# Squares summed over the blocks by VectorE ahead of one product, and the block-sparse queries as products of 512 columns, in a hybrid attention and PEER layer on eight cores

## The chip, the cores and the metric

The kernel runs on all 8 cores of one Trainium2 chip, as one program on each. The metric is the device time of the slowest core in microseconds (us); lower is better. Each core has TensorE (matmul and weight load), VectorE, ScalarE, GpSimd and SyncE; each works through its own list in order, and they meet at semaphores. The transfers from HBM run on 16 DMA engines for each core. SyncE issues the loads of the weights, GpSimd the gathers, ScalarE one small load.

## The reference

One decoder layer for 256 tokens of width 1024, all in float32:

```python
mod = silu(c) @ w_ada + b_ada                 # six vectors: shift, scale, gate, twice
h = rmsnorm(x, g_mix) * (1 + sc_a) + sh_a
z = h @ w_in                                  # c_q 768, c_kv 256, k_rope 32, mq 512, mk 512, mv 512
y = concat(mla(c_q, c_kv, k_rope), moba(mq, mk, mv)) @ w_out
x = x + gt_a * y
h = rmsnorm(x, g_ffn) * (1 + sc_f) + sh_f
x = x + gt_f * peer_ffn(h)                    # 8 heads x top 16 of 128^2 experts, gathered
return rmsnorm(x, g_final)
```

`rmsnorm` divides by the root of the mean of the squares over the 1024 features. `mq` are the queries of the 8 block-sparse (MoBA) heads of 64 features each; with 256 tokens there is one block, so their attention is plain causal attention with a bias. `rope` turns the MLA queries and keys by angles that come from the positions.

## The kernel before, in words

**Split.** Each core owns 32 of the 256 tokens (`OWN`). Keys and values are computed for all tokens on every core, queries and all that follows only for the own 32. A row of 1024 features of 32 tokens is kept as four quarters of partitions (`quarter(j)` is partitions 32j to 32j+31), each with 256 columns.

**Layout at the start.** `XT` is x transposed: 128 partitions, `KD` = 8 blocks of features, 256 tokens. `SQ` has its squares (ScalarE, line 418). TensorE sums them over the partitions with a matrix of ones, eight products that add up in bank 2 (line 835). ScalarE takes the root (line 420) and VectorE the reciprocal (line 583) and multiplies `XT` by it (line 584). `s_xsq`, `s_xss` and `s_xrt` hand these on.

**The modulation.** `w_ada` is 24 loads of 1 MB (`load_ada(m)`, line 322), each two blocks of features of one of the six vectors. They go through a ring of five buffers (`ADA`, and `EARLY_ADA` or `LATE_ADA`). `modulation(v)` (line 821) multiplies each block in four quarter products and raises `s_used`; the load m from the fifth on waits until the buffer's two blocks are used. m = 0 to 7 are the vectors `SC_A` and `SH_A`; m = 8 to 23 come later, the first of them only once `s_zq` and `s_uq` are up, since `LATE_ADA` lies over `W_Q`. The tail of SyncE's list is: `KEYS` (waits for `s_uq`), m = 8 to 19, four loads of `W_PQ`, m = 20 to 23, the output.

**TensorE's order.** Rows of gains, `SC_A` blocks 0 and 1, the sum of squares, the mask and the own rows of x (lines 839, 842), the rest of `SC_A`, `SH_A`, then the keys' latents (line 868), `k_rope`, the MoBA keys (line 886), the own queries from `W_Q` (lines 906 and 909), MLA keys (line 916) with the small transposes between (lines 925, 928), scores, `W_UQ` (line 950, raises `s_uq`), values with `GT_A` between them (lines 959, 821), probabilities, `SC_F`, the output projection (line 1021), `SH_F`, the PEER keys, `GT_F`, and the sum over gathered experts (line 1081).

**The own queries.** For each of 8 blocks of features, three products of 256 columns (`c_q`) go to quarters 0 to 2 of bank 6, and four of 128 columns (`mq`) to quarters 0 to 3 of bank 7. ScalarE copies bank 7 to `MQ` (line 447) and then squares bank 6 (line 448); VectorE copies bank 6 (line 634). One transpose of 128 x 128 (line 925) turns `MQ`; ScalarE spreads it into `QM`.

**VectorE's order at the start.** Selector rows, `SAME`, eleven instructions for the angles (lines 562 to 573, the last raises `s_ang`, for which ScalarE's sine waits), the mask, `XO`, the reciprocal and the product over `XT`, then the gains and shifts.

Of the kernel before, what the change touches and what calls it, by code (L numbers as in the profile page):

```python
# [21 lines left out]
ALU = mybir.AluOpType  # L22
ACT = mybir.ActivationFunctionType
AX = mybir.AxisListType

P = 128
CORES = 8
T = 256
TT = T // P
OWN = T // CORES  # L30
Q4 = P // OWN
D = 1024
KD = D // P
DQ = D // Q4
HALVES = DQ // P
EPS = 1e-6
Q_LORA, KV_LORA = 768, 256
# [77 lines left out]
def build(nc, const, bias, xT, w_ada, w_ckv, w_mk, w_q, w_mv, w_uq, w_ukv, w_out,  # L115
# [3 lines left out]
    def place(name, at, shape, dt=F32):  # L119

        return nc.alloc_sbuf_tensor_at(name, shape, dt, offset=base + 4 * at)
# [11 lines left out]
    W_Q = place("W_Q", 11264, [P, KD, Q_LORA + HEADS * HDIM])  # L133
    LATE_ADA = place("LATE_ADA", 11264, [P, RING - RING_OWN, PAIR * D])
    S = place("S", 15360, [P, GROUPS, T])
    PT = place("PT", 16384, [P, GROUPS, TT, P])
    VN = place("VN", 17408, [P, TT, HEADS * HDIM])
    VM = place("VM", 18432, [P, TT, HEADS * HDIM])
# [10 lines left out]
    SQ = place("SQ", 27648, [P, KD, T])  # L149
    ANG = place("ANG", 29696, [P, 2, T])  # L150
    SQ2 = place("SQ2", 30208, [P, CKV, T])
    RS = place("RS", 30720, [P, T])
    RSK = place("RSK", 30976, [P, T])
    MROW = place("MROW", 31232, [P, 2, DQ])
# [4 lines left out]
    XT = place("XT", 41984, [P, KD, T])  # L159
# [12 lines left out]
    at = [45056]  # L172
# [10 lines left out]
    IDENT = CONST[:, C_IDENT:C_IDENT + P]  # L183
# [3 lines left out]
    MASK = put("MASK", [P, T])[:]  # L187
# [3 lines left out]
    ONES = put("ONES", [P, P])  # L191
# [5 lines left out]
    GTA = put("GTA", [P, DQ])  # L197
    GAIN2 = put("GAIN2", [P, DQ])

    MQ = place("MQ", at[0], [P, P])  # L200
    GTF = put("GTF", [P, DQ])
    XO = put("XO", [P, DQ])
    CQR = place("CQR", at[0], [P, DQ])
# [48 lines left out]
    def quarter(j):  # L252
        return slice(j * OWN, (j + 1) * OWN)

    with ExitStack() as ctx:
        PS = ctx.enter_context(nc.psum_tensor("PS", [P, 8, 512], F32))

        def sem(name):
            return ctx.enter_context(nc.semaphore(name))
# [11 lines left out]
        s_same, s_maskr, s_xor, s_wkr = (sem(n) for n in ("s_same", "s_maskr", "s_xor", "s_wkr"))  # L271

        s_silu, s_silur, s_selv, s_ones, s_used, s_grow, s_growc = (
            sem(n) for n in ("s_silu", "s_silur", "s_selv", "s_ones", "s_used", "s_grow", "s_growc"))
        s_xsq, s_xss, s_xrt, s_mrow, s_mcol, s_gain, s_shift, s_hd, s_ha = (
            sem(n) for n in ("s_xsq", "s_xss", "s_xrt", "s_mrow", "s_mcol", "s_gain", "s_shift", "s_hd", "s_ha"))
        s_ang, s_trig, s_trigo, s_trqt, s_trq = (sem(n) for n in ("s_ang", "s_trig", "s_trigo", "s_trqt", "s_trq"))

        s_ckv, s_ckvsq, s_ckvss, s_ckvrt, s_ckvn, s_kr, s_krt, s_mk, s_km = (
# [1 line left out]
        s_zq, s_mqr, s_mqt, s_qm, s_cqsq, s_cqr, s_cqt, s_cqn, s_cqss, s_cqrt = (  # L281
            sem(n) for n in ("s_zq", "s_mqr", "s_mqt", "s_qm", "s_cqsq", "s_cqr", "s_cqt", "s_cqn", "s_cqss", "s_cqrt"))
# [118 lines left out]
        def _(act):  # L401
# [42 lines left out]


            act.wait_ge(s_zq, 1)
            nc.scalar.copy(MQ[:], PS[:, 7, 0:P]).then_inc(s_mqr, 1)
            A(CQR[0:CQP, :], PS[0:CQP, 6, 0:DQ], ACT.Square, accum_out=STAT[0:CQP, 0, 0:1]).then_inc(s_cqsq, 1)

            def into_blocks(to, bank, ready):  # L450
# [53 lines left out]
            for a in range(HALVES):  # L504
                ins = nc.scalar.copy(H2R[:, a], H2T[:, a, :].rearrange("p (j t) -> p j t", t=OWN).unsqueeze(2)
                                     .broadcast_to([P, Q4, Q4, OWN]))
# [29 lines left out]
        def _(dve):  # L536
            V = nc.vector
            done = [0]

            def step(ins):  # L540

                ins.then_inc(s_dve, 1)
                done[0] += 1
                dve.wait_ge(s_dve, done[0])


            n = VECTORS * Q4
# [9 lines left out]
             .then_inc(s_same, 1)  # L557


            r = slice(0, 2 * ROPE)  # L560
            a, b = ANG[r, 0, :], ANG[r, 1, :]
            step(V.tensor_copy(b, SMALL[R_POS:R_POS + 2 * ROPE, :].bitcast(I32)))
# [8 lines left out]
            a, b = ANG[r, 0, :], ANG[r, 1, :]  # L571
            step(V.scalar_tensor_tensor(out=b, in0=a, scalar=-1.0, in1=a, op0=ALU.mult, op1=ALU.max))
            V.tensor_scalar(a, b, -1.0, HALF_PI, ALU.mult, ALU.add).then_inc(s_ang, 1)


            dve.wait_ge(s_maskr, 1)
            V.tensor_copy(MASK, PS[:, 7, 0:T])
            dve.wait_ge(s_xor, 1)
            V.tensor_copy(XO[:], PS[:, 6, 0:DQ])


            dve.wait_ge(s_xrt, 1)
            step(V.reciprocal(RS[:], RS[:]))
            step(V.tensor_tensor(XT[:], XT[:], RS[:].unsqueeze(1).broadcast_to([P, KD, T]), ALU.mult))


            def column(v):
# [78 lines left out]
            for twice in range(2):  # L666
                ins = V.tensor_tensor(QRR[:, :, twice, :], ROT[:, 0], ROT[:, 1], ALU.add)
            ins.then_inc(s_qr, 1)
            dve.wait_ge(s_qt, 1)
            for h in range(2):  # L670
                ins = V.tensor_copy(QRD[0:2 * ROPE, :, :, h, :],
                                    PS[0:2 * ROPE, 1, h * P:(h + 1) * P].rearrange("p (g q t) -> p g q t", q=2, t=OWN))
# [59 lines left out]
            for h in range(PER):  # L732
# [3 lines left out]
                for v, i, scores, left in sides:  # L736
                    ins = V.max(v[:, 0:TOP], scores)
                step(ins)
                for v, i, scores, left in sides:
                    ins = V.match_replace(left, v[:, 0:TOP], scores, LOWEST)  # L740
                step(ins)
                for v, i, scores, left in sides:
                    V.max(v[:, TOP:TOPK], left)
                    ins = V.max_index(i[:, 0:TOP], v[:, 0:TOP], scores)
                step(ins)
                for v, i, scores, left in sides:
                    ins = V.max_index(i[:, TOP:TOPK], v[:, TOP:TOPK], left)
# [28 lines left out]
            for b in range(BATCHES):  # L776
# [3 lines left out]
                c = slice(BATCH * b, BATCH * (b + 1))  # L780
# [19 lines left out]
        def _(pe):  # L800
            mm = nc.tensor.matmul
            transpose = nc.tensor.transpose
# [24 lines left out]
            for a, v in enumerate((G_FFN, G_FINAL)):  # L827
                ins = select_row(v, PS[:, 3, a * DQ:(a + 1) * DQ], True)
# [1 line left out]
            pe.wait_ge(s_silur, 1)  # L830
            modulation(SC_A, range(2))
            pe.wait_ge(s_ones, 1)
            for k in range(KD):
                pe.wait_ge(s_xsq, k + 1)
                ins = mm(PS[:, 2, 0:T], ONES[:], SQ[:, k, :], start=(k == 0), stop=(k == KD - 1))  # L835
            ins.then_inc(s_xss, 1)

            pe.wait_ge(s_same, 1)
            mm(PS[:, 7, 0:T], SAME[R_MASK:R_MASK + OWN, :], SMALL[R_MASK:R_MASK + OWN, :], start=True, stop=True).then_inc(s_maskr, 1)
            for k in range(KD):  # L840
                j, a = divmod(k, HALVES)
                ins = mm(PS[quarter(j), 6, a * P:(a + 1) * P], XT[:, k, 0:OWN], IDENT, start=True, stop=True)
# [19 lines left out]
            for i in range(CKV):  # L862
                for k in range(KD):
                    if i == 0:
                        h_ready(k)
                    if i == 0 and k == 0:
                        pe.wait_ge(s_xrt, 1)
                    ins = mm(PS[:, 2, i * T:(i + 1) * T], W_C[:, k, i * P:(i + 1) * P], XT[:, k, :],  # L868
                             start=(k == 0), stop=(k == KD - 1))
# [3 lines left out]
            for k in range(KD):  # L873
                ins = mm(PS[0:2 * ROPE, 3, 0:T], W_KR[:, k].rearrange("p two d -> p (two d)"), XT[:, k, :],
                         start=(k == 0), stop=(k == KD - 1))
# [18 lines left out]
            for i in range(CKV):  # L894
                ins = mm(PS[:, 3, T:2 * T], ONES[:], SQ2[:, i, :], start=(i == 0), stop=(i == CKV - 1))
# [5 lines left out]
            for k in range(KD):  # L901
                if k % 4 == 0:
                    pe.wait_ge(s_wq[k // 4], 16)
                own = XT[:, k, 0:OWN]
                for j in range(CQ_QUARTERS):
                    mm(PS[quarter(j), 6, 0:DQ], own, W_Q[:, k, j * DQ:(j + 1) * DQ], start=(k == 0), stop=(k == KD - 1))
                for j in range(Q4):
                    c = slice(Q_LORA + j * P, Q_LORA + (j + 1) * P)
                    ins = mm(PS[quarter(j), 7, 0:P], own, W_Q[:, k, c], start=(k == 0), stop=(k == KD - 1))
            ins.then_inc(s_zq, 1)  # L910


# [9 lines left out]
            mla_keys(0)  # L922
            pe.wait_ge(s_trq, 1)
            pe.wait_ge(s_mqr, 1)
            transpose(PS[:, 1, 0:P], MQ[:], IDENT).then_inc(s_mqt, 1)
            pe.wait_ge(s_cqr, 1)
            for a in range(HALVES):
                ins = transpose(PS[:, 3, a * CQP:(a + 1) * CQP], CQR[0:CQP, a * P:(a + 1) * P], IDENT[0:CQP, 0:CQP])
# [18 lines left out]
            for k in range(CQ):  # L947
                a, j = k % HALVES, k // HALVES
# [235 lines left out]
```

## Time and profile before

| | |
|---|---|
| Time, median of 3 runs | 262.83 us (262.11 to 263.81) |
| Time of the profiled execution | 260.9 us |
| Its span, slowest core (core 4) | 259.1 us; all cores 258.0 to 259.1 |
| TensorE matmul, weight load | 159.9 us (62%), 88.7 us (34%) |
| VectorE, ScalarE, GpSimd | 92.4 us (36%), 33.8 us (13%), 39.7 us (15%) |
| DMA | 83.53 MB, 322 GB/s over the span |
| Chain that ended last | DMA 50%, TensorE 35%, VectorE 6%, issue 3% |

The span is from the first to the last instruction of the slowest core; the profiled execution's time is 1.8 us more than its span. Busy time of an engine is the time in which it had at least one instruction under way. The chain is followed back from the last instruction: at each step to what released it.

### The profile page before, as it was taken

How to read it: one execution, taken by the hardware profiler on the slowest of the kernel's cores; microseconds unless marked ns; L12 is line 12 of the kernel's file. 1: busy time of each engine (PE TensorE's matmuls, PEld its weight loads, DVE VectorE, ACT ScalarE, POOL GpSimd, SP SyncE). 2: the span in 40 equal slices, each digit the busy share in tenths (PEclk: the TensorE clock that was granted, in tenths of full speed). 3: DMA queues.
4: the chain of work that ended last, by engine and by line, in shares of the span. 5: the costliest groups of instructions: out<-in, count | busy, mean ns of one | idle time of the engine just before them, and what ended most of it. 6: DMA issues, size and time to landing. Idle time of an engine off the chain costs nothing.

```text
span 259.1 us, 3294 instructions; the slowest of 8 cores (258.0 to 259.1 us)
## 1 busy us (share of the span) xinstructions
PE 159.9 (62%) x1381; PEld 88.7 (34%) x1381; DVE 92.4 (36%) x239; ACT 33.8 (13%) x78; POOL 39.7 (15%) x62
## 2 busy tenths in 40 slices
PE   0698659999999989979567960233240505050852
PEld 0364228688774422345245520101020202020421
DVE  0618020041022020023007999544343434354623
ACT  1603021200151210130010202000000000000020
POOL 2000010000000000000000473060614232633000
PEclk9999658999999988999955575575557555556595
DMA  7999999999999999999999999999999999999960
GB/s 204 307 325 319 354 336 359 341 326 356 324 363 326 333 336 357 335 312 316 329 341 352 349 358 320 345 339 344 340 352 341 334 320 338 344 341 317 320 222 20
DMA packets 11535, 83.53 MB, mean 322 GB/s; under 512 B 1280, under 2 KB 1536, under 8 KB 2816
## 3 DMA queue, kind: packets, MB, share of 16 engines
q1 hardware_dynamic: 6192, 49.55, 56.6%
q0 software_dynamic: 5184, 33.56, 38.0%
q8 instruction: 11, 0.18, 0.3%
q10 hardware_dynamic: 144, 0.21, 0.3%
q14 instruction: 4, 0.03, 0.0%
HBM read 83.18 MB, written 0.13 MB: 322 GB/s over the span
## 4 chain that ended last, share of the span: by engine, by line
DMA 50%; PE 35%; DVE 6%; issue 3%; POOL 2%; SPq 1%; POOLq 1%; ACT 1%; DVEq 0%
DMA G<-uv_tab,EXPERT 24%; DMA G<-uv_tab,HALF_ROW 7%; DMA W_C<-w_ckv 6%; DMA LATE_ADA<-w_ada 6%; PE PS L886 5%; DMA W_PQ<-w_pq 5%; PE PS L821 4%; PE PS L1081 4%; PE PS L868 3%; PE PS L959 3%; DMA CONST<-const 3%; PE PS L835 2%; POOL G L386 2%; DVE G L779 1%; PE PS L1021 1%
## 5 line engine op out<-in xcount | busy, mean ns | idle before, releaser
L1081 PE MATMUL PS<-G,WSEL 128*32 128x256 f32 x256 | 28.4, 609 | 67.2 <-DVE WSEL L785 64.8
L779 DVE CUSTOM_DVE_ANT_0 G<-G,PS 128x1024 f32<-128x1024 f32 x32 | 39.0, 1221 | 43.7 <-DMA G<-uv_tab,EXPERT 41.6
L386 POOL DMA_INDIRECT G<-uv_tab,EXPERT x28 | 28.5, 1019 | 120.8 <-DVE EXPERT L726 74.1
L1081 PEld LDWEIGHTS PS<-G,WSEL 128*32 128x32 f32 x256 | 10.3, 161 | 84.8 <-DVE WSEL L785 71.2
L821 PE MATMUL PS<-ADA,SILUR 128*32 128x256 f32 x240 | 20.7, 482 | 4.2 <-DMA ADA<-w_ada 4.2
L959 PE MATMUL PS<-W_MV,XT 128*128 128x512 f32 x32 | 17.2, 655 | 0.0
L886 PE MATMUL PS<-XT,W_MK 128*128 128x256 f32 x64 | 14.2, 381 | 0.0
L821 PEld LDWEIGHTS PS<-ADA,SILUR 128*32 128x32 f32 x240 | 8.0, 131 | 16.1 <-issue 8.7
L523 ACT ACTIVATE GE<-DOT 128x4 f32<-128x4 f32 x8 | 1.6, 205 | 88.4 <-DVE DOT L779 88.4
L886 PEld LDWEIGHTS PS<-XT,W_MK 128*128 128x128 f32 x64 | 12.1, 190 | 1.7
L808 PE MATMUL PS<-CONST,SELV 32*128 32x256 f32 x16 | 6.9, 548 | 9.1 <-DVE SELV L550 9.1
L821 PE MATMUL PS<-LATE_ADA,SILUR 128*32 128x256 f32 x112 | 8.9, 426 | 5.7 <-DMA LATE_ADA<-w_ada 5.7
L1044 PE MATMUL PS<-W_PQ,H2T 128*32 128x128 f32 x128 | 7.7, 421 | 2.7 <-DMA W_PQ<-w_pq 2.7
L868 PE MATMUL PS<-XT,W_C 128*128 128x256 f32 x32 | 8.6, 435 | 0.8 <-DMA W_C<-w_ckv 0.8
L395 POOL DMA_INDIRECT G<-uv_tab,HALF_ROW x8 | 8.0, 1004 | 6.9 <-PE PS L1081 4.8
L959 PEld LDWEIGHTS PS<-W_MV,XT 128*128 128x128 f32 x32 | 5.6, 197 | 7.0 <-issue 6.9
L868 PEld LDWEIGHTS PS<-XT,W_C 128*128 128x128 f32 x32 | 7.1, 224 | 2.4 <-DMA W_C<-w_ckv 1.2
L808 PEld LDWEIGHTS PS<-CONST,SELV 32*128 32x128 f32 x16 | 3.5, 250 | 11.1 <-DVE SELV L550 9.1
L1044 PEld LDWEIGHTS PS<-W_PQ,H2T 128*32 128x32 f32 x128 | 5.7, 168 | 4.4 <-DMA W_PQ<-w_pq 2.1
L821 PEld LDWEIGHTS PS<-LATE_ADA,SILUR 128*32 128x32 f32 x112 | 3.1, 114 | 12.0 <-DMA LATE_ADA<-w_ada 7.5
L681 DVE COPY PT<-PS 128x512 f32<-128x512 f32 x1 | 0.7, 692 | 16.4 <-PE PS L997 16.4
L372 POOL COPY W_KR<-W_C 128x256 f32<-128x256 f32 x1 | 0.6, 552 | 36.1 <-DMA W_C<-w_ckv 36.1
(212 smaller groups left out, 187.8 us busy)
## 6 DMA issues: line engine op xcount, KB each, us to landing
ADA<-w_ada SPq DMA_DIRECT2D x15, 1024.0 KB, 13.6
LATE_ADA<-w_ada SPq DMA_DIRECT2D x7, 1024.0 KB, 10.7
W_Q<-w_q SPq DMA_DIRECT2D x2, 2560.0 KB, 31.4
W_OUT<-w_out SPq DMA_DIRECT2D x2, 2048.0 KB, 27.7
W_PQ<-w_pq SPq DMA_DIRECT2D x4, 1024.0 KB, 13.6
W_UQ<-w_uq SPq DMA_DIRECT2D x1, 2304.0 KB, 43.4
EARLY_ADA<-w_ada SPq DMA_DIRECT2D x2, 1024.0 KB, 21.0
W_MK<-w_mk SPq DMA_DIRECT2D x2, 1024.0 KB, 19.5
```

The lines of the kernel that those rows point to most:

```text
L386: pool.indirect_dma_start(G[:, slot, :], None, uv_tab, bass.IndirectOffsetOnAxis(ap=EXPERT[:, pick:pick + 1], axis=0), bounds_check=EXPERT ...
L395: pool.indirect_dma_start(G[:, slot, half * D:(half + 1) * D], None, uv_tab.rearrange("e (two d) -> (e two) d", two=2), bass.IndirectOffse ...
L779: V.tensor_tensor_reduce(g, g, hrep, 1.0, 0.0, ALU.mult, ALU.add, DOT[:, pick:pick + 1]).then_inc(s_dot, 1)
L808: return mm(o, SELV[r, v * Q4:(v + 1) * Q4, :].rearrange("p j t -> p (j t)"), SMALL[r, :], start=True, stop=stop)
L821: ins = mm(PS[quarter(j), ADA_BANK[v], 0:DQ], SILUR[:, k, :], ada_tile(m)[:, side * D + j * DQ:side * D + (j + 1) * DQ], start=False, stop ...
L835: ins = mm(PS[:, 2, 0:T], ONES[:], SQ[:, k, :], start=(k == 0), stop=(k == KD - 1))
L868: ins = mm(PS[:, 2, i * T:(i + 1) * T], W_C[:, k, i * P:(i + 1) * P], XT[:, k, :], start=(k == 0), stop=(k == KD - 1))
L886: ins = mm(PS[:, 4 + i // 2, i % 2 * T:(i % 2 + 1) * T], W_MK[:, i, k, :], XT[:, k, :], start=(k == 0), stop=(k == KD - 1))
L959: ins = mm(PS[:, bank, :], XT[:, k, n * P:(n + 1) * P], W_MV[:, k, :], start=(k == 0), stop=(k == KD - 1))
L1021: ins = mm(PS[quarter(j), 5, 0:DQ], OT[:, a, quarter(q)], W_OUT[:, k, j * DQ:(j + 1) * DQ], start=(k == 0), stop=(k == KD - 1))
L1044: ins = mm(PS[quarter(s), 6, c], H2T[:, a, quarter(j)], W_PQ[:, h, k, s * P:(s + 1) * P], start=(k == 0), stop=(k == KD - 1))
L1081: ins = mm(PS[quarter(j), 4, 0:DQ], WSEL[:, b % 2, r, :], g[:, j * DQ:(j + 1) * DQ], start=(pick == 0), stop=(pick == SLOTS - 1))
```

## The change

It does four things. VectorE adds the eight blocks of `SQ` into `SQS` in one reduction, and TensorE makes one product with the ones, of `SQS`, in place of eight. VectorE's instructions for the mask, `XO`, the reciprocal and the product over `XT` come ahead of the eleven for the angles. The `mq` product is one of 512 columns, into partitions 0 to 31 of bank 7, in place of four of 128 columns into four quarters. `MQ` is then 32 partitions by 512 columns, lies elsewhere, and four transposes of 32 x 128 bring it to where the one transpose of 128 x 128 did.

```diff
@@ -133,6 +133,7 @@
     S = place("S", 15360, [P, GROUPS, T])
+    MQ = place("MQ", 15360, [P, Q4 * P])
...
@@ -149,6 +150,7 @@
     SQ2 = place("SQ2", 30208, [P, CKV, T])
+    SQS = place("SQS", 30208, [P, T])
...
@@ -197,7 +199,6 @@
-    MQ = place("MQ", at[0], [P, P])
...
@@ -444,7 +445,7 @@
             act.wait_ge(s_zq, 1)
-            nc.scalar.copy(MQ[:], PS[:, 7, 0:P]).then_inc(s_mqr, 1)
+            nc.scalar.copy(MQ[0:OWN, :], PS[0:OWN, 7, :]).then_inc(s_mqr, 1)
...
@@ -557,6 +558,21 @@
+            dve.wait_ge(s_xsq, KD)
+            V.tensor_reduce(SQS[:], SQ[:].rearrange("p k t -> p t k"), AX.X, ALU.add).then_inc(s_xsqs, 1)
+
+            dve.wait_ge(s_maskr, 1)
+            V.tensor_copy(MASK, PS[:, 7, 0:T])
+            dve.wait_ge(s_xor, 1)
+            V.tensor_copy(XO[:], PS[:, 6, 0:DQ])
+
+            dve.wait_ge(s_xrt, 1)
+            step(V.reciprocal(RS[:], RS[:]))
+            step(V.tensor_tensor(XT[:], XT[:], RS[:].unsqueeze(1).broadcast_to([P, KD, T]), ALU.mult))
+
             r = slice(0, 2 * ROPE)
             a, b = ANG[r, 0, :], ANG[r, 1, :]
...
@@ -571,17 +587,6 @@
             V.tensor_scalar(a, b, -1.0, HALF_PI, ALU.mult, ALU.add).then_inc(s_ang, 1)
-
-            dve.wait_ge(s_maskr, 1)
-            V.tensor_copy(MASK, PS[:, 7, 0:T])
-            dve.wait_ge(s_xor, 1)
-            V.tensor_copy(XO[:], PS[:, 6, 0:DQ])
-
-            dve.wait_ge(s_xrt, 1)
-            step(V.reciprocal(RS[:], RS[:]))
-            step(V.tensor_tensor(XT[:], XT[:], RS[:].unsqueeze(1).broadcast_to([P, KD, T]), ALU.mult))
...
@@ -830,10 +835,8 @@
             pe.wait_ge(s_ones, 1)
-            for k in range(KD):
-                pe.wait_ge(s_xsq, k + 1)
-                ins = mm(PS[:, 2, 0:T], ONES[:], SQ[:, k, :], start=(k == 0), stop=(k == KD - 1))
-            ins.then_inc(s_xss, 1)
+            pe.wait_ge(s_xsqs, 1)
+            mm(PS[:, 2, 0:T], ONES[:], SQS[:], start=True, stop=True).then_inc(s_xss, 1)
...
@@ -904,9 +907,7 @@
                 for j in range(CQ_QUARTERS):
                     mm(PS[quarter(j), 6, 0:DQ], own, W_Q[:, k, j * DQ:(j + 1) * DQ], start=(k == 0), stop=(k == KD - 1))
-                for j in range(Q4):
-                    c = slice(Q_LORA + j * P, Q_LORA + (j + 1) * P)
-                    ins = mm(PS[quarter(j), 7, 0:P], own, W_Q[:, k, c], start=(k == 0), stop=(k == KD - 1))
+                ins = mm(PS[0:OWN, 7, :], own, W_Q[:, k, Q_LORA:], start=(k == 0), stop=(k == KD - 1))
             ins.then_inc(s_zq, 1)
...
@@ -922,7 +923,9 @@
             pe.wait_ge(s_mqr, 1)
-            transpose(PS[:, 1, 0:P], MQ[:], IDENT).then_inc(s_mqt, 1)
+            for j in range(Q4):
+                ins = transpose(PS[:, 1, quarter(j)], MQ[0:OWN, j * P:(j + 1) * P], IDENT[0:OWN, 0:OWN])
+            ins.then_inc(s_mqt, 1)
```

## Rows read from the trace of the kernel before

**Rows 1.** The page, part 2: the span in 40 slices of 6.5 us.
```profile
PEclk9999658999999988999955575575557555556595
DMA  7999999999999999999999999999999999999960
GB/s 204 307 325 319 354 336 359 341 326 356 324 363 326 333 336 357 335 312 316 329 341 352 349 358 320 345 339 344 340 352 341 334 320 338 344 341 317 320 222 20
```

**Rows 2.** The page, parts 3 and 6: DMA queues (packets, MB), issues (KB each).
```profile
q1 hardware_dynamic: 6192, 49.55, 56.6%
...
q10 hardware_dynamic: 144, 0.21, 0.3%
...
ADA<-w_ada SPq DMA_DIRECT2D x15, 1024.0 KB, 13.6
...
W_PQ<-w_pq SPq DMA_DIRECT2D x4, 1024.0 KB, 13.6
```

**Rows 3.** The chain in order of time: start, length in us, what.
```profile
22.49 15.45 DMA W_C<-w_ckv
...
121.83 12.24 DMA W_PQ<-w_pq
```

**Rows 4.** Timeline, 8 to 35 us: start, us, engine, line, xcount, idle before.
```profile
8.44 2.54 ACT L418 ACTIVATE SQ<-XT 128x256 f32<-128x256 f32 x8
...
13.63 0.28 DVE L573 TENSOR_SCALAR ANG<-ANG 32x256 f32<-32x256 f32 x1
...
13.78 5.35 PE L835 MATMUL PS<-SQ,ONES 128*128 128x256 f32 x16
...
28.38 1.94 PE L821 MATMUL PS<-ADA,SILUR 128*32 128x256 f32 x16 [2.90 <-DMA ADA<-w_ada]
```

**Rows 5.** Line 649, a reduction: durations in ns, first and last start.
```profile
L649 DVE TENSOR_REDUCE NMAX<-S x2: 686/686/686, 77.8 to 92.2; 128x2 f32<-128x512 f32 x2
```

**Rows 6.** Lines 906 and 909, the own queries, each by its line.
```profile
L906 PE MATMUL PS<-W_Q,XT x48: 379/379/403, 65.3 to 70.1; 128*32 128x256 f32 x48
...
L909 PE MATMUL PS<-W_Q,XT x64: 272/273/297, 65.3 to 70.4; 128*32 128x128 f32 x64
```

**Rows 7.** Timeline, 65 to 86 us: the own queries, what follows, and products of 512 columns.
```profile
65.28 0.42 PE L906 MATMUL PS<-W_Q,XT 128*32 128x256 f32 x3
...
70.75 0.27 ACT L447 COPY MQ<-PS 128x128 f32<-128x128 f32 x1 [4.78 <-PE PS L909]
...
71.48 0.42 DVE L634 COPY CQR<-PS 96x256 f32<-96x256 f32 x1 [10.09 <-ACT CQR L448]
...
78.93 7.13 PE L959 MATMUL PS<-W_MV,XT 128*128 128x512 f32 x16
```

**Rows 8.** Timeline, core 4: a ScalarE copy of 512 columns, and TensorE at 94 us.
```profile
19.54 0.58 ACT L422 COPY GROWS<-PS 128x512 f32<-128x512 f32 x1
...
94.23 0.64 PE L821 MATMUL PS<-LATE_ADA,SILUR 128*32 128x256 f32 x8 [1.27 <-DMA LATE_ADA<-w_ada]
```

**Rows 9.** Stretches: window, length, busy of PE, PEld, DVE, ACT, POOL, clock, DMA share, GB/s; core 4.
```profile
97.00:99.00 2.00, 2.00 (x6) 0.50 (x2) 0.00 (x0) 0.00 (x0) 0.00 (x0) 0.50 1.05 373
...
0.00:114.20 114.20, 96.51 (x695) 58.17 (x699) 23.40 (x52) 25.00 (x55) 3.10 (x26) 0.93 0.98 330
...
60.00:114.00 54.00, 51.77 (x426) 28.23 (x427) 7.37 (x19) 12.05 (x31) 0.52 (x1) 0.97 0.99 342
```

**Rows 10.** The same view, core 0.
```profile
93.00:95.00 2.00, 2.00 (x13) 0.72 (x12) 1.17 (x2) 0.77 (x3) 0.00 (x0) 1.00 0.99 344
```

**Rows 11.** SyncE's issues: load m = 17 on core 4.
```profile
114.24 0.33 SPq L322 DMA_DIRECT2D ADA<-w_ada  x1
```

**Rows 12.** SyncE's issues: load m = 17 on core 0.
```profile
112.60 0.33 SPq L322 DMA_DIRECT2D ADA<-w_ada  x1
```

**Rows 13.** SyncE's issues: load m = 17 on core 3.
```profile
111.61 0.33 SPq L322 DMA_DIRECT2D ADA<-w_ada  x1
```

**Rows 14.** Cores: from the first to the last instruction, granted TensorE clock.
```profile
core 3: 258.0 us, clock 0.759
```

More of the change, by code:

```diff
@@ L274, in build @@
             sem(n) for n in ("s_silu", "s_silur", "s_selv", "s_ones", "s_used", "s_grow", "s_growc"))
-        s_xsq, s_xss, s_xrt, s_mrow, s_mcol, s_gain, s_shift, s_hd, s_ha = (
-            sem(n) for n in ("s_xsq", "s_xss", "s_xrt", "s_mrow", "s_mcol", "s_gain", "s_shift", "s_hd", "s_ha"))
+        s_xsq, s_xsqs, s_xss, s_xrt, s_mrow, s_mcol, s_gain, s_shift, s_hd, s_ha = (
+            sem(n) for n in ("s_xsq", "s_xsqs", "s_xss", "s_xrt", "s_mrow", "s_mcol", "s_gain", "s_shift", "s_hd", "s_ha"))
         s_ang, s_trig, s_trigo, s_trqt, s_trq = (sem(n) for n in ("s_ang", "s_trig", "s_trigo", "s_trqt", "s_trq"))
```

## The prediction, as put on record before the changed kernel was seen

> **What bounds the kernel now.** I read the page's 40 slices first. The DMA line is 9 from the second slice to the 38th, and the rate lies near 340 GB/s almost throughout [rows 1]: the bytes set the time, unless the queue runs dry. So an instruction saved on an engine is worth something only if it makes a transfer be issued before the queue is empty, and one added costs something only if it makes it come after. The chain in order of time says the same: it alternates between waits for transfers (`W_C` lands at 22.49 + 15.45 = 37.94, `W_PQ` at 134.07) [rows 3] and stretches of TensorE. The longest is from 38 to 79 us, where the only wait for a transfer in TensorE's waits is that for `W_C` at its start; after 79 us it meets one wait of 1.27 us for `LATE_ADA` on core 4 at 94.23 [rows 8] and none on core 0, where TensorE is busy through that stretch [rows 10]. Then I looked for where the queue is thin. Up to 114.20 us core 4 moved 114.2 x 0.330 = 37.7 MB [rows 9]. SyncE's queue carries 49.55 MB in all; without what is issued at or after load m = 17 (seven loads of `w_ada` and four of `W_PQ`, 1.049 MB each, and 0.13 MB of output) it is 37.9 MB [rows 2], and with the small loads outside that queue about 38.2. So when m = 17 is issued at 114.24 [rows 11] some 0.5 MB is left, 1.5 us at 342 GB/s [rows 9]: the queue would be empty at 115.7. That issue waits for TensorE (`s_used`, the ring of five). The two slices there, 110 to 123 us, are low at 312 and 316 GB/s [rows 1]. That is the point at which lateness of TensorE becomes time.
>
> **The sum of squares.** Removed: seven of eight products of line 835. The eight take 13.78 to 19.13, 5.35 us, 0.67 each [rows 4]. Added: one VectorE reduction of 2048 elements. The nearest row is 512 elements in 0.686 us [rows 5]; in proportion 2.7 us. That row reads neighbours, here the elements are 256 apart; I bound it by 2.1 us (one part of the row's time being fixed) below and twice 2.7 above. ScalarE ends the squares at 8.44 + 2.54 = 10.98 [rows 4], so the sum is there at 13.7 (16.5 at worst), just when TensorE is free for it (13.78). `s_xss` comes at about 14.5 instead of 19.13: TensorE, ScalarE's root and VectorE's product over `XT` are 4.6 us earlier. Queued behind the new wait on VectorE are only the mask, `XO` and the reciprocal, all of which waited until after 19 us before. On TensorE the rest of `SC_A` stands behind `s_xsqs`; it needs loads that land one every 3 us.
>
> What it buys: nothing. TensorE next waits for the fifth load of the ring (2.90 us before 28.38) [rows 4], and line 868 starts on the landing of `W_C` at 37.94 [rows 3]. Loads m = 6, 7 and `W_C` are issued some 4 us earlier, but behind the same bytes; the DMA is already full then [rows 1]. Cover: those waits. If it were gone, up to 4.6 us would be gained (the second rival).
>
> **Angles later.** They end at 13.91 now [rows 4]. VectorE's work began after 8, so all eleven cost less than 5.9 us. Behind the product over `XT`, which ends near 20, they end by 26. Waiting for them: ScalarE's sine, and behind it on ScalarE the scaling of `XT`, which waits for the shift near 37 anyway; `TRIGO` comes after that, and SyncE's `W_OUT` waits for `s_trig` but also for `s_ckvn` near 58. The first `MROW` copy is needed only near 30. Cost 0, with 10 us of cover.
>
> **The own queries.** This is the term that counts. Before, all products into different quarters run beside each other: the first product of 256 columns and those of 128 start within 0.03 us, and 112 records (48 + 64) [rows 6] take 65.28 to about 70.7 (the copy that waits for them starts at 70.75) [rows 7], 5.4 us. Price of columns: eight products of 512 take 7.13 us, 0.87 each, 0.43 for 256 and 0.22 for 128 [rows 7]. A quarter's stream before is 8 x (0.43 + 0.22) = 5.2 us, which agrees with 5.4; so quarters are the unit. After, the product of 512 columns runs in quarter 0 alone, behind the `c_q` product of that quarter: 8 x (0.43 + 0.87) = 10.4 us. Cost **+5.2 us** of TensorE. Ends: 0, if the whole were bound by the number of records, which fall from 112 to 64; +5.4 if nothing overlaps. I take 5.2, because the stream reproduces the row.
>
> The Trainium skill, page "TensorE: Matmul & The Clock Gate", Part 2, has TensorE's sequencer spend about 62 ns on each matmul when it is decoded in software. By that rule the loop before would be 112 x 62 ns = 6.9 us, and the change would cost 3.5 us instead of 5.2, the sum below being 1.7 lower; the row shows 5.4 us for them, 48 ns each, so I go by the columns.
>
> **The copy and the transposes.** ScalarE's copy of `MQ` grows from 0.27 us [rows 7] to the 0.58 of another of 512 columns [rows 8]: +0.31, and line 448 and VectorE's copy (line 634, [rows 7]) behind it are later by that; TensorE waits for that copy, so +0.3. Four transposes in place of one fit into this wait; uncovered they cost at most 0.4. `MQ` now lies in `S` and `W_Q`'s place, which is free between them. Sum on TensorE up to `s_uq` and all behind it: 5.2 + 0.3 = **+5.5 us**.
>
> **From TensorE to the time.** `KEYS` and m = 8 go from 79 to 84.6 us, when 0.5 to 1 MB is still queued: nearly dry, little lost, and what is lost there is not lost twice. At 94 us core 4 loses its wait of 1.27 us, and with it perhaps the fall of the clock to 0.5 that followed (97 to 99 us) [rows 9], some 1.5 us; core 0 had neither [rows 10] and carries the whole 5.5. Load m = 17 moves from 112.60 [rows 12] to 118.1 on core 0, and to between 117 and 118.5 on core 4. The queue is empty at 115.7. With 0.8 us until data flows (an estimate: the first slice of the span is 0.7 busy, so 1.9 us pass from the first instruction [rows 1]) the DMA engines stand still 118.1 + 0.8 - 115.7 = 3.2 us. Loads 17 and 18 last 2.1 MB / 0.342 = 6.1 us and m = 19 comes 6.3 us after 17: +0.2. Of the thin stretch before, 13 us at 8% below 342 GB/s is 1 us, and half of that is now part of the gap: -0.5. Sum **+2.9 us**. Everything behind (the landings of `W_PQ`, the experts, the gathers) shifts with it. Ends: 0, if the bytes are regained later, and +5.5.
>
> A check from the cores: core 3 issues m = 17 at 111.61, 2.63 us before core 4 [rows 11, 13], and is done at 258.0 [rows 14] against the span of 259.1: 0.4 us of time for each us of lateness. Past the empty point it should go to 1; by the slope alone 5.5 would be +2.3.
>
> The profiled execution is 260.9 us, so 263.8 after; it lies 1.9 below the median of 262.83. On the median: **265.7 us**.
>
> **Rivals.**
> 1. *The lost bytes are regained.* After a gap the DMA runs faster than 342 GB/s until it has caught up. Against it: no 54 us of the trace are above 342 [rows 9]; for it: single slices of 356 to 364 [rows 1], and the slope of 0.4. Time 262.8 to 264.3. The Trainium skill, page "DMA: Bandwidth & Descriptors", Specifications, puts a core's share of HBM at about 358 GB/s; at that rate 130 us could take back 6 us, a result of 262.8, but no long stretch here shows it.
> 2. *The saving at the start arrives (not slower).* If `W_C` and m = 7 land earlier because they are issued 4 us earlier, line 868 starts up to 4 us earlier and TensorE is late by only 1.5 us at m = 17: 114.1 on core 0, before the queue is empty. It decides once the shift of line 868 passes 2.5 us. Against it: the DMA share is full there. Time 262.8, down to 261.5 if the dip of the clock goes too.
> 3. *The clock falls in the query loop.* One quarter at work could count as little activity; from 130 to 150 us the clock is 0.5 while TensorE works in short products most of the time [rows 1]. Against it: it stays full in short products from 111 to 123. At half clock the half of the loop costs 5 more and all behind it: 270 to 272.
>
> **Chances.** Forecast 0.54 (264.6 to 267), rival 1 0.19, rival 2 0.12, rival 3 0.12, something else that makes it faster 0.03. Range: leaving out most of rival 3 and the lower part of rival 2: 262.4 to 268.5. A measurement tells about 1%, 2.6 us, from no change. Slower by more: 0.7 of the forecast and rival 3, 0.50. Faster by more: 0.05. Within: 0.45.
>
> **What would show it.** Line 835 with two records near 13.8; line 868 still at 38; the query loop 10.4 us long at full clock, `s_uq` 5.5 us later; m = 17 issued near 118 with a low DMA share from 115 to 119; the rest shifted alike. Wrong: a query loop of under 8 us, line 868 before 36, or a DMA share that stays full around 116 us.

## The result, and the profile after

The changed kernel takes 266.7 us in the median, the kernel before, beside it on the same chip, 262.8 us: +3.9 us. The ratio is 1.0142 (95% interval 1.0108 to 1.0176), which is +3.7 us. These medians and all ratios leave out executions in a slower state of the chip, one of five after and two of five before (with them the medians are 266.97 and 263.81 us), and of the profiled executions only that of e1 below is in it, by its core 0 alone, so that the means of e1 are those of its other seven cores. The profiled execution of the changed kernel took 267.46 us, its span is 265.7 us on core 6. The page, part 2, of the changed kernel (40 slices of 6.6 us; beside it [rows 1]):

```profile
PEclk9999757999999999999955575575555575556595
DMA  6999999989999899997999999999999999999960
GB/s 156 303 350 323 353 319 357 351 314 356 338 353 326 241 295 343 333 340 247 324 308 347 336 339 338 328 348 333 342 350 334 352 332 315 343 347 310 313 220 20
```

There are two holes in the DMA line where there was none: the slices of 241 and 295 GB/s (86 to 100 us) and the one of 247 (120 to 126 us). The first is the one that the prediction had called "nearly dry, little lost".

**The start.** The chain of waits of the changed kernel in order of time (start, length in us, what):

```profile
11.94 3.67 DVE SQS L562
...
15.75 1.19 PE PS L839 x2
...
22.94 15.55 DMA W_C<-w_ckv
39.19 9.29 PE PS L871 x32
...
125.65 14.07 DMA W_PQ<-w_pq
```

and the timeline of the same stretch, with the idle time ahead of each group in brackets:

```profile
16.98 0.47 ACT L421 ACTIVATE RS<-PS,CONST 128x256 f32<-128x256 f32 x1 [3.77 <-PE PS L839]
...
21.34 2.29 DVE L573 TENSOR_TENSOR XT<-XT,RS 128x2048 f32<-128x2048 f32 x1
...
27.50 0.28 DVE L589 TENSOR_SCALAR ANG<-ANG 32x256 f32<-32x256 f32 x1
```

The reduction takes 3.67 us, and one product of 1.19 stands where eight took 5.35 [rows 4]. Still the chain goes on with the same wait for `W_C` as before [rows 3]. The line that waits for it (868, now 871) starts at 38.3 us in the mean over the eight cores in both kernels. The saving at the start is real and ends in that wait.

**The own queries.** Lines 909 and 910 of the changed kernel, each by its line (durations in ns, first and last start), then the timeline behind them:

```profile
L909 PE MATMUL PS<-W_Q,XT x48: 378/379/404, 67.1 to 76.4; 128*32 128x256 f32 x48
```
```profile
L910 PE MATMUL PS<-W_Q,XT x16: 592/592/593, 67.5 to 77.0; 128*32 128x512 f32 x16
```
```profile
77.63 0.57 ACT L448 COPY MQ<-PS 32x512 f32<-32x512 f32 x1 [9.85 <-PE PS L910]
...
78.58 0.43 PE L927 MATMUL PS<-CONST,MQ 32*128 32x32 f32 x4
```

The copy starts at 77.63, so the loop takes 10.5 us (67.09 to 77.6), where [rows 6, 7] show 5.4. The copy of 512 columns takes 0.57; the four transposes are done in 0.43, before the next ones can start (they wait for VectorE's `CQR` until 79.11).

**Where it becomes time.** Stretches of core 6 (columns as in [rows 9]):

```profile
67.00:77.60 10.60, 10.60 (x66) 3.78 (x65) 0.00 (x0) 0.58 (x1) 0.00 (x0) 1.00 0.99 338
86.00:88.00 2.00, 2.00 (x13) 0.93 (x6) 1.21 (x6) 0.76 (x4) 0.00 (x0) 1.00 0.48 156
88.00:90.00 2.00, 2.00 (x6) 0.90 (x5) 0.00 (x0) 0.00 (x0) 0.00 (x0) 1.00 0.74 211
...
118.00:120.00 2.00, 1.70 (x30) 0.72 (x18) 0.26 (x1) 0.00 (x0) 0.00 (x0) 1.00 0.53 217
120.00:122.00 2.00, 1.78 (x36) 1.10 (x40) 0.16 (x1) 0.00 (x0) 0.00 (x0) 1.00 0.52 160
...
160.00:250.00 90.00, 25.68 (x228) 9.87 (x232) 43.37 (x94) 3.29 (x11) 29.42 (x30) 0.56 0.99 335
```

During the loop TensorE is at its full clock (1.00) and the DMA is full. The holes come later, each right behind an issue on SyncE's queue that waited for TensorE: `KEYS` (and m = 8 to 10 behind it), and load m = 17, here on core 6.

```profile
86.25 0.33 SPq L351 DMA_DIRECT2D KEYS<-keys  x1
...
118.53 0.33 SPq L323 DMA_DIRECT2D ADA<-w_ada  x1
```

The eight cores of the changed kernel, sorted by when `KEYS` is issued, with what the DMA moved around the two issues:

| Core | `KEYS` issued (us) | GB/s, 80 to 98 us | m = 17 issued (us) | GB/s, 110 to 130 us | Span (us) |
|---|---|---|---|---|---|
| 3 | 83.53 | 334 | 115.81 | 293 | 261.4 |
| 1 | 84.61 | 335 | 116.88 | 298 | 261.7 |
| 4 | 84.79 | 324 | 117.07 | 303 | 261.3 |
| 5 | 85.05 | 322 | 117.33 | 295 | 262.6 |
| 7 | 85.47 | 325 | 117.75 | 299 | 262.9 |
| 2 | 85.97 | 317 | 118.25 | 292 | 262.4 |
| 6 | 86.25 | 289 | 118.53 | 306 | 265.7 |
| 0 | 86.34 | 291 | 118.62 | 310 | 264.1 |
| Mean; before | 85.25; 79.9 | 317; 337 | 117.5; 112.8 | 299.5; 328 | 262.8; 258.5 |

The queue runs empty at about 86 us: from 80 to 98 us a core that issues at 84.6 has lost nothing, one at 86.3 has lost 18 x (337 - 290) / 337 = 2.5 us. Between them it is no clean step (322 GB/s at 85.05), and the early cores seem to gain from the late ones. From 88 to 92 us core 0, then core 1:

```profile
88.00:92.00 4.00, 4.00 (x11) 1.81 (x10) 0.00 (x0) 0.00 (x0) 0.00 (x0) 1.00 0.97 287
88.00:92.00 4.00, 4.00 (x13) 1.99 (x12) 0.03 (x1) 0.35 (x1) 0.00 (x0) 1.00 1.02 415
```

Core 1 had a dip of its own from 86 to 88 us (297 GB/s) and makes up for it at 415; cores 3 and 7 do the same at 402 and 406. So for a few us, while others stand still, a core can run well above its usual rate. The mean of the cores reaches only 352 GB/s from 90 to 92 us (341 before): most of the loss stays.

Those who lost there lose a little less at the second hole. The means, each against 337 or 336 GB/s: 18 x 20 / 337 = 1.1 us at the first, 20 x 28.25 / 336 = 1.7 at the second, and 0.4 from 98 to 110 us (341 before, 330 now). The second hole has two parts, one behind m = 17 (198 GB/s in the mean from 118 to 120 us) and a smaller one behind m = 19, which waits for TensorE in the same way (270 from 124 to 126 us).

The whole account is bytes moved by 160 us, in the mean over the cores: 52.90 MB before, 51.54 after. The 1.36 MB missing are worth 4.1 us at the 335 GB/s that both kernels hold from 160 to 250 us (336.2 before, 335.9 after); measured were 3.7 to 3.9. Of the 4.1 us, 3.2 are the three terms above, 0.3 were lost before 80 us and 0.6 from 130 to 160 us.

### The profile page after: what moved, and what is told of

It reads as the page before. It is cut to its first block, busy times and chain, and to the rows that moved or that the text cites. A ratio compares the mean times of both kernels' runs of the same rounds, so it can differ in the third digit from the quotient of the medians.

```text
span 265.7 us, 3176 instructions; the slowest of 8 cores (261.3 to 265.7 us)
## 1 busy us (share of the span) xinstructions
PE 163.4 (62%) x1322; PEld 86.2 (32%) x1322; DVE 96.0 (36%) x240; ACT 34.1 (13%) x78; POOL 39.5 (15%) x62
## 4 chain that ended last, share of the span: by engine, by line
DMA 45%; PE 39%; DVE 7%; issue 4%; POOL 2%; ACT 2%; POOLq 1%; SPq 0%; DVEq 0%
DMA G<-uv_tab,EXPERT 23%; DMA G<-uv_tab,HALF_ROW 7%; DMA W_C<-w_ckv 6%; PE PS L962 6%; DMA W_PQ<-w_pq 5%; PE PS L889 5%; PE PS L826 4%; PE PS L1084 4%; PE PS L871 3%; DMA CONST<-const 3%; PE PS L910 2%; PE PS L909 2%; POOL G L387 2%; DVE SQS L562 1%; DVE G L784 1%
## 5 line engine op out<-in xcount | busy, mean ns | idle before, releaser
L826 PE MATMUL PS<-ADA,SILUR 128*32 128x256 f32 x240 | 21.8, 505 | 5.6 <-DMA ADA<-w_ada 5.6
L962 PE MATMUL PS<-W_MV,XT 128*128 128x512 f32 x32 | 16.0, 619 | 0.0
L826 PE MATMUL PS<-LATE_ADA,SILUR 128*32 128x256 f32 x112 | 9.6, 457 | 6.9 <-DMA LATE_ADA<-w_ada 6.9
L871 PE MATMUL PS<-XT,W_C 128*128 128x256 f32 x32 | 9.3, 462 | 1.0 <-DMA W_C<-w_ckv 1.0
L910 PE MATMUL PS<-W_Q,XT 128*32 128x512 f32 x16 | 8.2, 592 | 0.0
L909 PE MATMUL PS<-W_Q,XT 128*32 128x256 f32 x48 | 8.1, 388 | 0.0
```

Of the source, the lines that this page charges most:

```text
L826: ins = mm(PS[quarter(j), ADA_BANK[v], 0:DQ], SILUR[:, k, :], ada_tile(m)[:, side * D + j * DQ:side * D + (j + 1) * DQ], start=False, stop ...
L910: ins = mm(PS[0:OWN, 7, :], own, W_Q[:, k, Q_LORA:], start=(k == 0), stop=(k == KD - 1))
L962: ins = mm(PS[:, bank, :], XT[:, k, n * P:(n + 1) * P], W_MV[:, k, :], start=(k == 0), stop=(k == KD - 1))
```

## Experiments

e1 to e4 ran on one chip, e5 to e8 on a second and e9 to e12 on a third, each time with the kernel before beside them. It took 266.25, 266.13 and 266.29 us there, 3.3 to 3.5 us more than on the chip of the result. "MB" is what a core's DMA had moved by 160 us in the profiled execution (mean of the cores).

| Kernel | Median (us) | Ratio to before | 95% interval | MB |
|---|---|---|---|---|
| e1 start alone | 266.31 | 0.9995 | 0.9969 to 1.0022 | 51.91 |
| e2 queries alone | 268.24 | 1.0083 | 1.0054 to 1.0112 | 51.00 |
| e3 other quarter | 266.12 | 1.0002 | 0.9983 to 1.0021 | 51.96 |
| e4 `W_PQ` early | 269.92 | 1.0138 | 1.0109 to 1.0167 | 50.62 |
| e5 changed kernel again | 268.05 | 1.0072 | 1.0045 to 1.0100 | 51.16 |
| e6 changed, ring earlier | 268.56 | 1.0090 | 1.0057 to 1.0124 | 51.00 |
| e7 before, loop twice | 268.54 | 1.0107 | 1.0072 to 1.0143 | 51.14 |
| e8 before, ring earlier | 266.67 | 1.0018 | 0.9997 to 1.0038 | 52.02 |
| e9 before, extra load | 269.34 | 1.0114 | 1.0085 to 1.0143 | 51.90 |
| e10 changed, extra load | 269.80 | 1.0130 | 1.0102 to 1.0157 | 51.70 |
| e11 changed kernel, third chip | 268.21 | 1.0074 | 1.0047 to 1.0102 | 50.92 |
| e12 changed, loop twice | 279.47 | 1.0493 | 1.0463 to 1.0523 | 47.36 |

### The two halves apart (e1, e2)

```diff
 # e1: the changed kernel with the old own queries, copy and single transpose
-                ins = mm(PS[0:OWN, 7, :], own, W_Q[:, k, Q_LORA:], ...)
+                for j in range(Q4): ins = mm(PS[quarter(j), 7, 0:P], own, W_Q[:, k, c], ...)
 # e2: the kernel before with the new ones; its eight products and its order of VectorE stay
```

> Only the start of the change: the reduction on VectorE, one product with the ones, the angles later; own queries as before. Theory (the start is covered by the loads, the queries cost everything): line 868's counterpart starts at the landing of W_C as before, 37 to 39 us by core; m = 17 is issued at 112 to 114 us; ratio to before 0.997 to 1.003. Rival (the start costs something by itself, through the reduction of 3.66 us or the later angles): ratio 1.005 or more. Rival (the start gains and the queries lose more than the whole): ratio 0.99 or less.

> Only the queries of the change (one product of 512 columns into quarter 0, four small transposes), start as before. Theory: the whole loss, ratio 1.011 to 1.018; the loop of the own queries 10.4 us long, two gaps in the DMA, near 86 and near 119 us. Rival (part of the loss comes from the start): ratio under 1.008.

The start alone is worth nothing (0.9995), as expected. The queries alone cost 0.83%, 1.9 us over e1, below the 1.1 to 1.8% that were expected. The whole change was not run on this chip; on the two others it costs 0.72 and 0.74% (e5, e11), no more than the queries alone cost here. So the loss is the loop's, and the saving at the start pays for none of it.

### The product in quarter 3 (e3)

```diff
-                ins = mm(PS[0:OWN, 7, :], own, W_Q[:, k, Q_LORA:], ...)
+                ins = mm(PS[P - OWN:P, 7, :], own, W_Q[:, k, Q_LORA:], ...)
```

The copy and the four transposes then read partitions 96 to 127. The `c_q` products use quarters 0 to 2.

> The changed kernel, but the product of 512 columns goes into quarter 3 (partitions 96 to 127), which the three c_q products leave free. The work and the number of instructions are those of the changed kernel. Theory (each quarter is a stream of its own, the longest decides): 8 x 0.87 = 7.0 us for the loop instead of 10.4, TensorE 3.4 us less late, m = 17 near 114.5; ratio to before 1.002 to 1.006. Rival (products are in order and one that is alone holds the others up, whatever its quarter): 10.4 us, ratio 1.014 as the change. Rival (records count): 5 us or less, ratio 1.000.

TensorE's timeline in e3 (core 2):

```profile
69.27 0.42 PE L909 MATMUL PS<-W_Q,XT 128*32 128x256 f32 x3
69.29 0.62 PE L910 MATMUL PS<-W_Q,XT 128*32 128x512 f32 x1
...
74.03 2.31 PE L910 MATMUL PS<-W_Q,XT 128*32 128x512 f32 x5
76.28 1.13 PE L917 MATMUL PS<-CKVN,W_UKV 128*128 128x256 f32 x4
```

The loop is 7.0 us (69.27 to 76.28), eight times 0.87: the longest quarter alone sets it. The products of 512 columns start 0.02 us behind the `c_q` ones, and at the end `c_q` is done while quarter 3 works off five records. So the 5.1 us by which the loop grew are not the price of fewer and wider products alone: 1.6 are (5.4 to 7.0), and 3.5 (7.0 to 10.5) come from putting them on a quarter that had work already. The time is that of the kernel before (1.0002); `KEYS` is issued at 82.7 us in the mean, ahead of the 86 us at which the queue runs empty, and m = 17 at 115.3, no later than in e1 (115.5; in e2 it is 118.3). The lateness fell into waits that TensorE has anyway: from 92 to 96 us core 2 is busy for all 4.00 us in e3 and for 1.98 in e1, and the clock that falls behind that wait (0.66 from 96 to 100 us in e1) stays at 1.00. The cost was less than expected (1.002 to 1.006), which fits a threshold and not a price for each us of TensorE.

### The same lateness by other work, and twice as much (e7, e12)

```diff
-            for k in range(KD):
+            for k in [*range(KD), *range(KD)]:
```

The loop of the own queries runs twice over the same data: in e7 in the kernel before (+5.2 us of TensorE), in e12 in the changed one (+10.4).

> The kernel before, with its whole loop of the own queries run twice (the second time over the first's result). It adds 5.2 us of TensorE in the same place and leaves ScalarE's copy and the transposes as they were. Theory (lateness of TensorE, by whatever work): ratio as the changed kernel and queries alone, 1.007 to 1.012. Rival (the 512 column product, the copy or the small transposes cost in another way): ratio under 1.004.

> The changed kernel with its loop of the own queries run twice: TensorE 10.4 us later again. Theory (past the empty point each us of lateness is a us of time): 10.4 us on top of the changed kernel, ratio 1.046 to 1.050. Rival (the DMA makes up for part of a gap, the rate behind it above the usual): under 8 us on top, ratio under 1.038.

Line 906 in e7 (core 4), twice the records of [rows 6] in the same form:

```profile
L906 PE MATMUL PS<-W_Q,XT x96: 379/379/403, 66.3 to 76.3; 128*32 128x256 f32 x96
```

e7 costs 1.07%, 2.4 us by the medians, as much as the changed kernel on that chip within the intervals, though none of the change is in it. So it is the lateness and not what the change writes or reads. e12 costs another 11.3 us over e11 for about 10.8 us of TensorE (`KEYS` at 97.0 instead of 86.2 in the mean). Behind the empty point each us costs about one. The page, part 2, of e12, and core 7 from 90 to 94 us, where nothing at all is moved while TensorE is busy:

```profile
GB/s 144 306 335 326 333 324 361 324 322 345 330 320 293 2 139 300 340 332 329 272 311 328 331 349 314 341 338 340 337 328 332 342 327 337 339 326 345 314 265 19
```
```profile
90.00:94.00 4.00, 3.86 (x23) 3.29 (x23) 0.94 (x3) 1.83 (x9) 0.00 (x0) 1.00 0.00 0
```

### Is it the empty queue, or TensorE behind it? (e9, e10, with e11)

```diff
                 load_ada(m)
+                if m == 16:
+                    sp.dma_start(EXTRA[:], w_ada[0]).then_inc(s_extra, 16)
```

1.05 MB that nobody reads are loaded ahead of m = 17 (the place for them, and the wait for them at the program's end, are left out above). Where the queue never empties they cost their 3.1 us; where it stands still they fill the hole.

> The kernel before with one more load of 1.05 MB, into a place that nobody reads, issued behind m = 16. Theory (before runs at what the bytes need): the bytes cost their transfer, 1.05 MB / 0.335 = 3.1 us, ratio 1.0117. Rival (before has slack in the DMA): 1.000 to 1.004.

> The changed kernel with the same further load in the same place, just ahead of the wait for m = 17. Theory (the loss is the standstill of the DMA while m = 17 is not issued): the bytes fall into the gap and cost less than in the kernel before, by as much as the change costs there. On a chip where the change costs 1.007: ratio to before 1.012 to 1.014, so 0.5% on top of the change, where the same bytes cost the kernel before 1.2%. Rival (the loss has another cause): it adds up, ratio 1.019.

> The changed kernel on the same chip as the two runs above, for their difference. Theory: 1.007 on a chip whose DMA is as slow as in the last runs, 1.014 on one like the first, where the queue runs empty earlier.

Core 7 from 112 to 126 us in e11, e10 and e9, in this order:

```profile
112.00:126.00 14.00, 12.63 (x217) 7.08 (x217) 2.83 (x7) 3.22 (x5) 0.00 (x0) 1.00 0.90 284
```
```profile
112.00:126.00 14.00, 12.63 (x212) 7.35 (x211) 2.84 (x8) 2.90 (x5) 0.00 (x0) 1.00 0.99 330
```
```profile
112.00:126.00 14.00, 11.28 (x216) 6.39 (x216) 3.26 (x10) 1.34 (x2) 0.00 (x0) 1.00 0.99 329
```

In the kernel before the load costs 3.05 us, all of its bytes. In the changed one it costs 1.6 (268.21 to 269.80), and the hole is gone (0.90 to 0.99, with TensorE's part of the stretch the same). About 1.5 us of standing DMA are filled, of the 1.9 that the change costs on this chip. Each of the three differences carries an interval of about 0.7 us to either side, so the 1.5 us is a size and no more; the traces say the same by the share. This is the most direct evidence that time goes in the second hole.

### Taking the first hole away (e5, e6, e8)

```diff
-                if m * PAIR == ADA_FIRST:
-                    sp.wait_ge(s_zq, 1)
...
+            for m in range(ADA_FIRST // PAIR, ADA_FIRST // PAIR + RING_OWN):
+                load_ada(m)
             sp.wait_ge(s_uq, 1)
             sp.dma_start(KEYS[:], keys).then_inc(s_keys, 16)
-            for m in range(ADA_FIRST // PAIR, 5 * KD // PAIR):
+            for m in range(ADA_FIRST // PAIR + RING_OWN, 5 * KD // PAIR):
                 load_ada(m)
...
```

The ring begins anew at m = 8, so that m = 8 to 10 no longer wait for the queries: e6 in the changed kernel, e8 in the kernel before. e5 is the changed kernel beside them.

> The changed kernel itself, beside the runs below. Theory (start costs nothing, queries cost all): the ratio of the queries-alone run, 1.008 (1.005 to 1.011), if the chips differ in how long TensorE had to wait for m = 8; 1.014 if the start adds the difference of 0.6%.

> The changed kernel with the ring begun anew at m = 8, so that m = 8, 9 and 10 go into the three buffers that are free and are issued right behind W_OUT, near 61 us, not behind s_uq. 3.1 MB more are queued when s_uq is late. TensorE as late as in the changed kernel. Theory (the last point at which the queue is empty decides, here m = 17): the gap near 87 us goes, the one near 119 us grows by as much, the ratio stays that of the changed kernel within 0.3%. Rival (each gap costs by itself): 2 to 3 us better than the changed kernel.

> The kernel before, with only the ring begun anew at m = 8 as above. m = 8 is queued ahead of KEYS and lands 1.5 us or more earlier; TensorE's wait for it and the fall of the clock to 0.5 behind it go, so m = 17 is issued 1.5 to 3 us earlier. Theory: the DMA stays full; ratio 0.990 to 0.998. Rival (the bytes alone set the end, the wait was covered): 0.999 to 1.001.

Core 4 in e6, then in e5:

```profile
84.00:92.00 8.00, 8.00 (x63) 4.18 (x63) 2.58 (x8) 1.32 (x5) 0.00 (x0) 1.00 0.97 323
118.00:122.00 4.00, 3.48 (x62) 1.88 (x58) 0.42 (x1) 0.00 (x0) 0.00 (x0) 1.00 0.61 178
```
```profile
84.00:92.00 8.00, 8.00 (x62) 4.14 (x63) 2.59 (x8) 1.27 (x5) 0.00 (x0) 1.00 0.97 324
118.00:122.00 4.00, 3.48 (x62) 1.88 (x58) 0.42 (x1) 0.00 (x0) 0.00 (x0) 1.00 0.75 289
```

Core 4 hardly has the first hole in either kernel. In the mean over the cores it is there in e5 and goes in e6: from 86 to 90 us the DMA moves 301 and then 328 GB/s, which is worth 0.3 us. The second hole is no smaller (303 and 300 GB/s in the mean from 110 to 130 us, on core 4 a share of 0.75 and then 0.61): what is issued earlier is also moved earlier, the second point is empty sooner, and TensorE reaches it no earlier. e6 (1.0090) and e5 (1.0072) can't be told apart. That excludes a gain of 2 to 3 us, but with a first hole of 0.3 us it can't show what such a hole costs by itself. On the chip of the result, where it is larger, no run takes it away; what it costs there is read from the bytes alone.

e8 shows the other side. It takes away TensorE's wait and its slower clock near 96 us, which e1 has in the same way as the kernel before. Core 4 in e8, then in e1:

```profile
92.00:96.00 4.00, 4.00 (x21) 1.84 (x19) 1.38 (x2) 0.53 (x3) 0.00 (x0) 1.00 1.04 346
96.00:100.00 4.00, 4.00 (x26) 1.17 (x22) 0.18 (x1) 0.56 (x3) 0.00 (x0) 1.00 0.95 322
...
112.00:126.00 14.00, 11.82 (x192) 6.55 (x181) 3.21 (x9) 0.46 (x2) 0.00 (x0) 1.00 1.00 333
```
```profile
92.00:96.00 4.00, 2.38 (x8) 1.12 (x7) 1.56 (x3) 1.09 (x4) 0.00 (x0) 1.00 0.99 314
96.00:100.00 4.00, 3.83 (x19) 1.16 (x20) 0.00 (x0) 0.00 (x0) 0.00 (x0) 0.63 1.00 340
112.00:126.00 14.00, 12.63 (x238) 7.24 (x235) 3.90 (x10) 2.62 (x5) 0.00 (x0) 1.00 1.00 330
```

TensorE's 1.6 us more of busy time in the first four us, and the full clock afterwards, buy nothing (1.0018): the DMA share from 112 to 126 us is 1.00 with and without them. Load m = 17 is issued at 114.2 us in the mean, 1.3 earlier than in e1 (which ran on another chip), and that buys nothing either. The expectation that it would be faster was wrong, and the rival, that bytes set the end, was right. Ahead of the empty point TensorE's time is free in both directions, as e3 shows for the other one.

### Filling the second hole with bytes that are needed (e4)

```diff
             for m in range(ADA_FIRST // PAIR, 5 * KD // PAIR):
                 load_ada(m)
-            for h in range(PER):
-                load_pq(h)
+                if m == 14:
+                    load_pq(0)
+            load_pq(1)
```

Half of `W_PQ` is loaded before the second hole instead of behind it.

> The changed kernel, with the first two of the four W_PQ loads issued behind m = 14 in place of behind m = 19, so that 2.1 MB more are queued when m = 17 is late. Same bytes, TensorE as late as in the changed kernel. Theory (lateness costs through the empty queue, at two places): the gap near 119 us goes, the one near 86 to 90 us stays; ratio to before 1.006 to 1.010. Rival (only the last gap counts, an earlier one is made up for): ratio 1.000 to 1.003. Rival (lateness of TensorE costs by itself, whatever the queue holds): ratio 1.014.

The page, part 2, of e4, core 3 in two stretches, and its chain:

```profile
GB/s 154 293 328 323 346 316 356 330 319 332 321 336 325 333 302 350 317 329 339 350 320 341 294 140 255 320 323 351 334 335 339 329 346 329 325 344 333 316 282 22
```
```profile
118.00:126.00 8.00, 6.18 (x106) 3.22 (x98) 1.71 (x5) 0.00 (x0) 0.00 (x0) 1.00 1.00 333
154.00:158.00 4.00, 4.00 (x66) 2.53 (x70) 3.72 (x15) 1.50 (x3) 1.15 (x1) 1.00 0.18 74
```
```profile
124.76 15.27 DMA LATE_ADA<-w_ada
```

The second hole is closed (1.00), and a third and larger one opens at 154 us (share 0.18): the modulation now waits until 140.0 for a load of `w_ada` that stands behind `W_PQ`, the routing comes later, and the gathers that should fill the DMA start late. The result is 1.0138, above the 1.006 to 1.010 that I had expected. That is the number of the last rival (TensorE's lateness costs by itself), though the trace shows another reason: the third hole was in no expectation. By 160 us e4 has 1.29 MB less than e1, which is 3.9 us; measured 3.6.

### What the MB column says

With 335 GB/s, the difference in bytes by 160 us, beside the difference in medians of kernels on one chip: e1 to e2 0.91 MB, 2.7 us (1.9); e1 to e3 -0.05, -0.1 (-0.2); e1 to e4 1.29, 3.9 (3.6); e8 to e7 0.88, 2.6 (1.9); e8 to e5 0.86, 2.6 (1.4); e11 to e12 3.56, 10.6 (11.3). One profiled execution each, and they agree to about 1 us; the order and the size hold for causes as different as an order of loads and a doubled loop. In e9 and e10, 1.05 of the MB are useless.

## Why the prediction was right or wrong

The median came at 266.7 us (forecast 265.7, range 262.4 to 268.5); the change was +3.7 to +3.9 us for +2.9 forecast. The mechanism held; one step that cost 1.1 us and more had been put at nearly nothing, and another was priced too high.

- **The sum of squares.** The reduction took 3.67 us for 2.7, between the two bounds; the single product 1.19, not 0.67. The root starts 2.2 us earlier, and 3.1 if one allows for `CONST`, which lands 0.9 us later on core 6 than on core 4 of before; 4.6 were forecast. Without consequence.
- **It buys nothing.** Right: the wait for `W_C` takes it, 38.3 us in both, e1 at 0.9995. Rival 2 falls with it.
- **Angles later.** Right at no cost: they end at 27.8, a little behind the 26 forecast.
- **The own queries.** Right: 10.5 us for 10.4, the columns of quarter 0. The rule of the Trainium skill, page "TensorE: Matmul & The Clock Gate", Part 2 (about 62 ns for each matmul that is decoded in software), would have had the loop before at 6.9 us and the change 1.7 smaller; the trace does not agree, and e3's 7.0 us for the same 64 records as the changed kernel's 10.5 shows that columns on one quarter set it, not the number of records. Rival 3 falls: the clock was 1.00 throughout.
- **Copy and transposes.** Right: 0.57 us, and the transposes lie in the wait for `CQR`. With them `KEYS` is 5.3 us later in the mean (5.5 forecast).
- **86 us, "nearly dry, little lost".** This is the step that failed. I read the level of the queue from one issue, on core 4, which issues `KEYS` 0.9 us ahead of the mean of the cores, and from its bytes. The queue was empty at about 86 us, and cores 0 and 6 came at 86.3: 2.5 us lost there, 1.1 in the mean, with 0.4 more until 110 us. The program ends with its slowest core, and those two cores end last in this execution (264.1 and 265.7 us), so the late cores count and not the typical one. The cost of this hole is read from the trace; no run has taken it away alone.
- **Core 4.** Right: its wait and its slow clock near 97 us [rows 9] are gone and m = 17 moves by 2.8 us only, to 117.07 (forecast 117 to 118.5); core 0's is at 118.62 (118.1).
- **The hole behind m = 17.** The place is right and its size was too large: 1.7 us in the mean for 2.9, because what was lost at 86 us puts off the moment at which the queue is empty. The two misses offset each other: 1.1 + 0.4 + 1.7 = 3.2, so that the number is nearer than its parts deserve, which is luck. Another 0.9 us of lost bytes, before 80 us and from 130 to 160, were in no term.
- **Almost nothing is regained.** Rival 1 falls: the rate from 160 to 250 us is 336.2 GB/s before and 335.9 after. The Trainium skill, page "DMA: Bandwidth & Descriptors", Specifications, puts a core's share at about 358 GB/s; over those 90 us no core in any run came above 339. Over 4 us, next to cores that stood still, the trace has 415; that gave the mean of the cores 352 for 2 us and no more.
- **The slope of 0.4 us** of time for a us of lateness, read across cores, lay on both sides of the empty point; e8 gives 0 ahead of it and e12 about 1 behind it.

What the prediction did not foresee is the chip. On the three other chips the kernel before takes 3.3 to 3.5 us more, and on two of them the change costs 0.7% instead of 1.4%. In the first 80 us e1 moved 317 GB/s where the kernel before on the first chip moved 325, and `KEYS` was issued only 0.2 us later (80.1 in the mean). More is then left in the queue when TensorE comes late. TensorE also waits for its loads there without the longer loop: from 90 to 98 us it is idle for 1.9 us in e1 and for 0.4 in the kernel before on the first chip. The longer loop uses up that wait first, so m = 17 moves by 2.8 us from e1 to e2 (115.5 to 118.3), where it moved by 4.7 on the first chip (112.8 to 117.5), and the costs are 1.9 and 3.7 to 3.9 us. This fits the threshold. Why those chips are slower at the start, no run shows, and how much of e5's and e11's smaller cost is scatter stays open too.

## What to carry to other kernels

Where bytes set the time, ask of each issue that waits for an engine how many bytes stand ahead of it, on the latest core as well as on the typical one: ahead of the empty point the engine's time is free, behind it each us costs about one. Moving a load to close one hole moves bytes away from the next, so look at the last point at which the queue depends on that engine. Products into different quarters of TensorE cost what the fullest quarter costs, so a wider product goes into the emptiest one: the changed kernel with its product in quarter 3 is as fast as the kernel before.

## What the runs showed of the hardware

- A product for an idle quarter passes earlier ones for other quarters: in e3 line 909, ahead of line 910 in each step of the loop, was done before 74.3 us, while line 910 went on until 76.3. Five records of line 910 started at 74.03 or later, and only two of them stand behind the last of line 909 in program order. The same 64 records took 10.5 us with the 512 columns in a quarter that has `c_q` too, and 7.0 in one of their own; the 112 records of the kernel before took 5.4.
- A VectorE reduction that reads elements 256 apart took 3.66 us for 2048 elements a partition, 1.79 ns each; neighbours took 1.34 ns each [rows 5].
- A DMA queue that has stood still does not catch up over a long stretch: from 160 to 250 us the mean of the cores lay between 330 and 336 GB/s in all fourteen kernels, whatever they had lost before. While other cores stand still, one core can run faster for some us: 415 GB/s on core 1 from 88 to 92 us in the changed kernel, when core 0 moved 287.
